# First norm in column blocks with filler products, a re-ordered second round, and modulation units moved to a later stage

## The chip, the cores and the metric

The kernel runs on the 8 cores of one Trainium2 chip. Each core computes the layer for all 1024 latent and 256 context tokens up to the mixer, and the rest for its own 128 latent tokens; nothing is exchanged between cores. The metric is the device time of the slowest core, in microseconds (us).

## The reference, cut to what matters

```
m_lat = split(silu(c) @ w_ada + b_ada, 9);  m_ctx = split(silu(c_ctx) @ w_ada + b_ada, 9)
ffn_sublayer(x, ...):                       # first and last sub-layer
    h = rmsnorm(x, g_pre) * (1 + scale) + shift
    a, b = split(h @ w_in)                  # 1024 -> 2 x 2816
    y = (silu(a) * b) @ w_out               # 2816 -> 1024
    return x + 0.5 * gate * rmsnorm(y, g_post)
h_lat, h_ctx = ffn_sublayer(x), ffn_sublayer(ctx)
a_lat, a_ctx = modulated norms of both; then latent attention and gated linear attention, w_out
h_lat = ffn_sublayer(h_lat + gate * rmsnorm(mixed))
```

`shift` and `scale` of the first sub-layer are the first two of the nine parts of `m`, so they come ahead of everything. Products are made at nearly f32 precision: each operand is split in a high and a low part (fp32r), and a product is three matmuls (`split3`, lines 61 to 63).

## The kernel before, in words

Each engine runs one list of instructions in order, written out by hand; semaphores tie them together. SyncE (SP) issues nearly all loads and stores in one order.

The start. `cond_spread` (line 325) spreads the two conditioning vectors over the partitions on TensorE. VectorE makes the 1024 scales (for latent and context, two columns) with `modulation` (line 358): one instruction over a [128, 1024] tile of `w_ada` gives 128 of them. TensorE makes the shifts (`shift_tensor`, line 336): the two conditioning columns are the weights, `w_shift` moves. Then ScalarE copies the two rows out (line 349), TensorE turns them into columns (line 344), and VectorE adds the bias (line 353). All of this is done for all 1024 columns before the first normalised operand is made. Loads run in the order written at lines 2857 on: four of eight scale tiles and four of eight shift tiles, two more scale tiles, the first 512 tokens, small constants, the rest.

The first norm (`n1_*`) comes in three parts q: 0 the first 512 latent tokens, 1 the 256 context tokens, 2 the other 512. ScalarE squares (line 620), TensorE sums by a product with ones (line 626), ScalarE takes the root (632, 633), VectorE scales (639), ScalarE makes the high part with the shift (647), VectorE the low part (653).

The first product (x by w_in) runs in H = 22 rounds. Rounds 0 and 1 are plain (`plain_rows`): tiles of 128 rows by two halves of tokens, named (round, tile), h. Rounds 2 to 21 use seven half-size products and sums of operands instead of eight products (`product`; VectorE's sums at line 1002, 716 and 675). The sums of token operands (`t_sum`, `t_high`, `t_low`) are made once, beside the plain rounds. B_LOWS is the count at which the last of them is split; SyncE's first modulation load waits for it and all later loads of the rounds stand behind.

`s_high` and `s_low` split weights (lines 726, 731) into a ring of slots. `times_plain`, `times` and `times_ctx` multiply silu(a) by b; results are stored to `u_op`. From round 2 on, each round has four slots at which VectorE makes one of the 80 remaining modulation units (`ada_unit`, line 358: load of 512 KB into the single buffer `ada_w`, one instruction of 1024 columns). The last one is made behind the rounds, with all gains (`ada_gains`).

The following stage is the product by `w_out` of the first sub-layer: operands s = 0, 1, ... are loaded into a ring of nine (`y_load`), split by ScalarE and VectorE (`y_high` 1273, `y_low` 1285 and 1288) and multiplied. `mixed()` writes the order of this and what is interleaved, as items placed behind step s.

`spare` (line 2029) already exists near the end of the kernel: it issues n products of ones by the identity into bank 5, and nothing reads them.

Of the kernel before, what the change touches and what calls it, by code (L numbers as in the profile page):

```python
# [21 lines left out]
P = 128  # L22
D = 1024
DK = D // P
# [4 lines left out]
FJ = FF // P  # L29
# [40 lines left out]
def build(nc, x_t, cond, cond_cols, w_shift, w_ada, b_ada, pre, post, f1_in, f1_out, f2_in, f2_out, w_ks, w_tm, w_ow,  # L70
          rope_wa, consts_d, mask_d, gnorm_d, w_qb, w_kvb, w_out, out):
    with ExitStack() as ctx:
# [40 lines left out]
        cond_all = [put("cond_latent", [P, D], F32, at=kb(24)), put("cond_context", [P, D], F32, at=cond_at)]  # L113
        cond_one = cond_all[1]
        cond_row = put("cond_row", [1, 2, D], F32, at=kb(8))
        cond_col = put("cond_col", [P, DK, 2], F32, at=kb(28))
        shift_w = [put(f"shift_w{k}", [P, D], F32, at=kb((48 if k < 4 else 164) + 4 * k)) for k in range(DK)]
        shift_rows = put("shift_rows", [2, D], F32, at=kb(16))
        ada_a_w = [put(f"ada_a_w{k}", [P, D], F32, at=kb((32, 36, 40, 44, 0, 4, 140, 144)[k])) for k in range(DK)]
# [20 lines left out]
        RING_AT = (120, 124, 128, 96, 100, 152)  # L140
# [148 lines left out]
        consts_in = sem("consts_in")  # L289
        CONSTS = 16 * 4  # L290
        filled = sem("filled")
        CONST_FILLS = 3
        ada_a_in = [sem(f"ada_a_in{i}") for i in range(DK // 2)]
        shift_in = [sem(f"shift_in{i}") for i in range(DK // 2)]
        ada_in = sem("ada_in")
        cond_in, cond_silu, ada_mul, gains_done = (sem(n) for n in ("cond_in", "cond_silu", "ada_mul", "gains_done"))
        shift_mm, shift_out, cond_mm = sem("shift_mm"), sem("shift_out"), sem("cond_mm")
# [4 lines left out]
        UNITS_C, LAST_UNIT = 3 * DK, len(UNITS) - 1  # L302

        def shift_load(sp, k):
            sp.dma_start(shift_w[k][:, :], w_shift[k]).then_inc(shift_in[k // 2], 16)
# [23 lines left out]
        def shift_tensor(pe, part):  # L329

            if part[0] == 0:
                pe.wait_ge(cond_silu, 1)
            for k in part:
                pe.wait_ge(shift_in[k // 2], 32)
                for i in range(2):
                    last = pe.matmul(bank[0:2, 2 + i, :], cond_col[:, k], shift_w[k][:, i * BANK:(i + 1) * BANK],
                                     start=(k == 0), stop=(k == DK - 1))
                last.then_inc(shift_mm, 1)

        def shift_turn(pe):  # L340
            pe.wait_ge(shift_out, 1)
            pe.wait_ge(consts_in, CONSTS)
            for k in range(DK):
                last = pe.transpose(bank[:, 1, 2 * k:2 * k + 2], shift_rows[:, k * P:(k + 1) * P], ident[0:2, 0:2])
            last.then_inc(shift_mm, 1)

        def shift_scalar(act):
            act.wait_ge(shift_mm, DK)
            act.activation(shift_rows[:, :], flat(bank[0:2, 2:4]), ACT.Copy).then_inc(shift_out, 1)

        def shift_vector(dve):
            dve.wait_ge(shift_mm, DK + 1)
            dve.tensor_tensor(mods[:, 0], bank[:, 1, 0:2 * DK].rearrange("p (k c) -> p k c", c=2), bada_sb[:, 0],
                              ALU.add).then_inc(gains_done, 1)
            dve.wait_ge(gains_done, 2)
# [5 lines left out]
        def ada_a_pair(dve, k):  # L361
            dve.wait_ge(ada_a_in[k // 2], 32)
            for c in range(2):
                if k == 0:
                    dve.wait_ge(cond_silu, 3 + 2 * c)
                for i in range(2):
                    done = 2 * k + 2 * c + i
                    if done >= 2:
                        dve.wait_ge(ada_mul, done - 1)
                    modulation(dve, mods[:, 1, k + i, c:c + 1], ada_a_w[k + i][:, :], cond_all[c][:, :], ada_a_junk[:, i])  # L370
# [2686 lines left out]
```

## Time and profile before

| | us |
|---|---|
| median of 3 runs | 1301.35 (1299.23 to 1306.17) |
| the profiled execution | 1299.92 |
| its span, slowest core (2) | 1298.1 |
| spans of all cores | 1288.8 to 1298.1 |

Mean granted clock is 0.988 to 0.994 of full on all cores. A row gives the start in us from the span's start and the duration; "idle before <-" names what ended the idle time of that engine. Matmul records overlap in the view, so the pace of matmuls is read from their starts or from the chain of waits, not from the durations.

### The profile page before, as it was taken

The numbers are of one execution on the slowest core, as the hardware profiler recorded it, in microseconds if no ns is written. First come the engines' busy times: TensorE is split into PE (matmuls) and PEld (weight loads), VectorE is DVE, ScalarE is ACT, GpSimd is POOL, SyncE is SP. The second block draws the span as 40 slices with busy tenths as digits, with TensorE's granted clock in tenths as the row PEclk, the third lists the DMA queues.
The fourth block names the chain that finished last, engine by engine and source line by source line (L and its number), as shares of the span: only waits on it lengthen the run. The fifth ranks groups of instructions, "written<-read, shape, count | busy, mean of one in ns | idle before, by whom it ended". The sixth has DMA issues, their size and how long they took to land.

```text
span 1298.1 us, 17404 instructions; the slowest of 8 cores (1288.8 to 1298.1 us)
## 1 busy us (share of the span) xinstructions
PE 1248.4 (96%) x6457; PEld 1032.6 (80%) x6457; DVE 913.9 (70%) x1358; ACT 541.3 (42%) x851; POOL 242.2 (19%) x363
## 2 busy tenths in 40 slices
PE   6999799999999999999899999999989999999998
PEld 1578688888888888888678888889778887688886
DVE  4668688887887887887856565888774342647986
ACT  2465222223223233223355454375564334446774
POOL 0035234333333343333300020000002100000000
PEclk9899899999999999999999999999999999999999
DMA  9801766765766756756888775488521000258792
GB/s 279 249 25 55 245 215 192 242 207 194 248 205 187 265 186 201 244 187 206 274 267 284 237 233 170 157 255 246 163 81 49 2 17 1 82 211 292 263 340 94
DMA packets 94134, 245.05 MB, mean 189 GB/s; under 512 B 11457, under 2 KB 25185, under 8 KB 91105
## 3 DMA queue, kind: packets, MB, share of 16 engines
q1 hardware_dynamic: 86306, 220.86, 53.1%
q0 software_dynamic: 7744, 23.08, 5.8%
q8 instruction: 52, 0.85, 0.3%
q14 instruction: 32, 0.26, 0.1%
HBM read 205.87 MB, written 38.03 MB: 188 GB/s over the span
## 4 chain that ended last, share of the span: by engine, by line
PE 75%; DVE 10%; DMA 9%; issue 3%; ACT 3%; SPq 1%; DVEq 0%; ACTq 0%
PE bank L61 21%; PE bank L62 21%; PE bank L63 21%; DMA ada_w<-in_w_ada 6%; DMA x<-in_x_t 2%; PE bank L626 2%; DVE ada_w L358 1%; PE bank L2000 1%; PE bank L2032 1%; DVE s_lo L731 1%; PE bank L2019 1%; PE bank L466 1%; DVE u_f L1002 1%; PE bank L1902 1%; PE bank L2008 1%
## 5 line engine op out<-in xcount | busy, mean ns | idle before, releaser
L61 PE MATMUL bank<-b_hi,s_hi 128*128 128x512 f32 x624 | 249.1, 399 | 10.7 <-DVE s_lo L731 8.3
L62 PE MATMUL bank<-b_lo,s_hi 128*128 128x512 f32 x624 | 245.3, 393 | 0.0
L63 PE MATMUL bank<-b_hi,s_lo 128*128 128x512 f32 x624 | 244.7, 392 | 0.0
L61 PEld LDWEIGHTS bank<-b_hi,s_hi 128*128 128x128 f32 x624 | 118.6, 190 | 38.5 <-DVE s_lo L731 13.4
L63 PEld LDWEIGHTS bank<-b_hi,s_lo 128*128 128x128 f32 x624 | 118.3, 190 | 25.4
L62 PEld LDWEIGHTS bank<-b_lo,s_hi 128*128 128x128 f32 x624 | 118.5, 190 | 23.6 <-issue 1.2
L61 PE MATMUL bank<-yu_hi,yw_hi 128*128 128x512 f32 x308 | 121.5, 394 | 8.2 <-DVE yu_lo L1288 7.0
L358 DVE CUSTOM_DVE_ANT_0 ada_w<-ada_w,cond_context 128x1024 f32<-128x1024 f32 x80 | 98.0, 1225 | 39.4 <-DMA ada_w<-in_w_ada 39.2
L62 PE MATMUL bank<-yu_lo,yw_hi 128*128 128x512 f32 x308 | 120.5, 391 | 0.0
L63 PE MATMUL bank<-yu_hi,yw_lo 128*128 128x512 f32 x308 | 120.3, 391 | 0.0
L904 POOL DMA_DIRECT2D w2s<-in_f_out x88 | 62.2, 711 | 237.6 <-DMA w_s<-w2s 157.3
L61 PE MATMUL bank<-bc_hi,s_hi 128*128 128x256 f32 x352 | 99.8, 283 | 0.0
L63 PE MATMUL bank<-bc_hi,s_lo 128*128 128x256 f32 x352 | 99.6, 283 | 0.0
L62 PE MATMUL bank<-bc_lo,s_hi 128*128 128x256 f32 x352 | 99.6, 283 | 0.0
L1285 DVE TENSOR_TENSOR yw_lo<-yw_raw,yw_hi 128x512 fp32r<-128x512 f32 x77 | 55.7, 724 | 58.2 <-ACT yw_hi L1273 57.9
L941 ACT ACTIVATE v<-v 128x512 f32<-128x512 f32 x40 | 25.3, 633 | 170.3 <-DVE v L1002 170.3
L726 ACT ACTIVATE s_hi<-comb 128x512 fp32r<-128x512 f32 x80 | 47.8, 623 | 96.2 <-PE bank L63 96.2
L731 DVE TENSOR_TENSOR s_lo<-comb,s_hi 128x512 fp32r<-128x512 f32 x80 | 54.7, 704 | 40.7 <-ACT s_hi L726 40.7
L1273 ACT ACTIVATE yw_hi<-yw_raw 128x512 fp32r<-128x512 f32 x77 | 48.5, 630 | 73.8 <-DMA yw_raw<-in_f_out 42.1
L61 PEld LDWEIGHTS bank<-yu_hi,yw_hi 128*128 128x128 f32 x308 | 58.2, 189 | 22.2 <-DVE yw_lo L1285 6.8
L2459 DVE TENSOR_TENSOR g_lo<-g_raw,g_hi 128x2048 fp32r<-128x2048 f32 (+1 forms) x42 | 72.2, 1777 | 1.1 <-ACT g_hi L2149 1.0
L726 ACT ACTIVATE s_hi<-w_raw 128x512 fp32r<-128x512 f32 x88 | 51.5, 621 | 42.5 <-PE bank L63 42.5
(346 smaller groups left out, 2798.2 us busy)
## 6 DMA issues: line engine op xcount, KB each, us to landing
ada_w<-in_w_ada SPq DMA_DIRECT2D x80, 512.0 KB, 4.4
w_raw<-in_f_in SPq DMA_DIRECT2D x44, 512.0 KB, 6.9
g_raw<-in_f_in SPq DMA_DIRECT2D x11, 2048.0 KB, 13.2
yu_raw<-u_op SPq DMA_DIRECT2D x77, 256.0 KB, 4.5
w2s<-in_f_out POOLq DMA_DIRECT2D x88, 128.0 KB, 3.8
w_s<-w2s POOLq DMA_DIRECT2D x44, 256.0 KB, 3.8
u_op<-v SPq DMA_DIRECT2D x44, 256.0 KB, 4.6
yw_raw<-w_s SPq DMA_DIRECT2D x44, 256.0 KB, 3.7
```

The source lines that it names most:

```text
L61: pe.matmul(acc, w[0], x[0], start=start, stop=False)
L62: pe.matmul(acc, w[0], x[1], start=False, stop=False)
L63: return pe.matmul(acc, w[1], x[0], start=False, stop=stop)
L358: dve.tensor_tensor_reduce(out=junk, in0=w, in1=by, scale=1.0, scalar=0.0, op0=ALU.mult, op1=ALU.add, accum_out=out).then_inc(ada_mul, 1)
L626: pe.matmul(acc, ones[:, :], n1_sq[:, i % 4, 0:acc.shape[-1]], start=k == 0, stop=k == DK - 1)\
L726: act.activation(s_hi[slot(g)][:, :, :], s_source(n, e), ACT.Copy).then_inc(s_hi_s, 1)
L731: dve.tensor_tensor(s_lo[slot(g)][:, :, :], s_source(n, e), s_hi[slot(g)][:, :, :].bitcast(F32), ALU.subtract)\
L904: pool.dma_start(w2s[:, a], f1_out[2 * p + a].rearrange("p (h m) -> p h m", h=2)[:, :, x * P:(x + 1) * P])\
L941: act.activation(v_block(b), v_block(b), ACT.Silu).then_inc(silu_s, 1)
L1273: act.activation(yw_hi[t][:, :], yw_raw[t][:, :], ACT.Copy).then_inc(s_hi_s, 1)
L1285: dve.tensor_tensor(yw_lo[t][:, :], yw_raw[t][:, :], yw_hi[t][:, :].bitcast(F32), ALU.subtract)\
L2459: return dve.tensor_tensor(dst, src, hi.bitcast(F32), ALU.subtract)
```

## The change

Four things are done.

1. Start. The shift weights are cut into four blocks of 256 columns (`shift_w`, 4 tiles of [128, 8, 256]), and each block goes through product, copy, turn and bias by itself. Scales are made one by one in the order `A_ORDER`, the latent ones ahead, and latent gains per group of columns. The first tokens are loaded behind the first two scale tiles. The first pair of plain blocks starts when the first two column groups of the operand are there, and the other blocks are made inside it (`beside=shifts`). `filler` products of ones by ones (128 columns) are put between.
2. Round 1. Block (1, 1), h = 0 moves from the end of the plain rounds to right behind (1, 0), h = 0. ScalarE copies bank 2 out for it. The context sums stand beside the later half of (1, 0), the sums of the other latent tokens behind (1, 1). The weight ring has two more slots for it.
3. The half h = 1 has a new order, and `times_plain(3)` and `silu` of the blocks move accordingly.
4. Modulation units: none in rounds 2 and 21 and none behind the rounds (71 slots in rounds 3 to 20). The nine others go into the following stage, at steps 5, 9, ..., 37, their loads one step behind.

```
-        UNIT_SLOTS = [(n, i) for n in range(2, FJ) for i in range(4) if (n, i) != (8, 0)]
-        UNIT_AT = {x: n for n, x in enumerate(UNIT_SLOTS[:len(UNITS)])}
+        UNIT_SLOTS = [(n, i) for n in range(3, FJ - 1) for i in range(4) if (n, i) != (9, 0)]
+        UNIT_AT = {x: n for n, x in enumerate(UNIT_SLOTS)}
+        UNITS_LATER = range(len(UNIT_SLOTS), len(UNITS))
...
+        def shift_tensor(pe, p):
+            if p == 0:
+                pe.wait_ge(cond_silu, 1)
+            if p >= 2:
+                pe.wait_ge(shift_done, p - 1)
+            pe.wait_ge(shift_in[p], 16)
             for k in range(DK):
+                last = pe.matmul(bank[0:2, 3 + p % 2, 0:2 * P], cond_col[:, k], shift_w[p][:, k], start=(k == 0),
+                                 stop=(k == DK - 1))
             last.then_inc(shift_mm, 1)
...
+        def shift_turn(pe, p):
+            if p == 0:
+                pe.wait_ge(mods_in, 48)
+            pe.wait_ge(shift_out, p + 1)
+            for j in range(2):
+                last = pe.transpose(shift_columns(p)[:, 2 * j:2 * j + 2], shift_rows[:, p % 2, j * P:(j + 1) * P], two[:, :])
+            last.then_inc(shift_turned, 1)
...
+        def filler(pe, n):
+            for _ in range(n):
+                pe.matmul(bank[:, 5, 0:P], ones[:, :], ones[:, :], start=True, stop=True)
...
         def x_load(sp, q):
...
+            if q == 2:
+                sp.wait_ge(shift_mm, 2)
...
         def first_tensor(pe):
+            def shifts(k):
+                if k % 2 == 0 or k == DK - 1:
+                    return
+                p = (k + 1) // 2
+                filler(pe, (0, 0, 12, 14)[p])
+                shift_tensor(pe, p)
+                filler(pe, 5)
+                shift_turn(pe, p)
+                filler(pe, 14)
+
             def context_sums(k):
+                if k >= 4:
+                    for j in range(2):
+                        n1_sum(pe, 1, 2 * (k - 4) + j)
...
+            plain_rows(pe, ((0, 0), (0, 1)), 0, beside=shifts)
+            plain_rows(pe, ((1, 0),), 0, beside=context_sums)
+            plain_rows(pe, ((1, 1),), 0)
+            for k in range(DK):
+                n1_sum(pe, 2, k)
+            pe.wait_ge(consts_in, 32)
             context_product(pe, 0, 0)
             context_product(pe, 0, 1)
             plain_rows(pe, ((0, 0), (1, 0)), 1)
             context_product(pe, 1, 0)
+            plain_rows(pe, ((1, 1),), 1)
+            context_product(pe, 1, 1)
             plain_rows(pe, ((0, 1),), 1)
-            plain_rows(pe, ((1, 1),), 1)
-            plain_rows(pe, ((1, 1),), 0)
-            context_product(pe, 1, 1)
...
+            for i, u in enumerate(UNITS_LATER):
+                at(5 + 4 * i, ("unit", u))
+                if u + 1 < len(UNITS):
+                    at(6 + 4 * i, ("unitl", u + 1))
...
         def _(sp):
             sp.dma_start(cond_col[:, :, :], cond_cols).then_inc(cond_in, 16)
             sp.dma_start(cond_row[:, :, :], cond.rearrange("(o c) d -> o c d", o=1)).then_inc(cond_in, 16)
+            ada_a_load(sp, 0)
+            ada_a_load(sp, 1)
             x_load(sp, 0)
+            ada_a_load(sp, 2)
+            ada_a_load(sp, 3)
+            for t, src in ((bada_sb, b_ada), (pre_sb, pre), (two, consts_d[0:2, 0:2])):
+                sp.dma_start(t[:], src).then_inc(mods_in, 16)
+            shift_load(sp, 0)
             w1_load(sp, 0)
+            shift_load(sp, 1)
+            for p in (2, 3):
+                ada_a_load(sp, 2 * p)
+                ada_a_load(sp, 2 * p + 1)
+                shift_load(sp, p)
             x_load(sp, 1)
             w1_load(sp, 1)
+            for t, src in ((post_sb, post), (const_sb, consts_d)):
+                sp.dma_start(t[:], src).then_inc(consts_in, 16)
             x_load(sp, 2)
...
         def _(pe):
             pe.wait_ge(filled, CONST_FILLS)
             cond_spread(pe)
+            filler(pe, 44)
             for k in range(DK):
                 n1_sum(pe, 0, k)
+            shift_tensor(pe, 0)
+            filler(pe, 5)
+            shift_turn(pe, 0)
+            filler(pe, 14)
             first_tensor(pe)
...
         ScalarE, start:
             n1_rooted(act, 0)
             s_high(act, 0, 0)
             s_high(act, 0, 2)
+            for p in range(PARTS):
+                shift_scalar(act, p)
+                for k in (2 * p, 2 * p + 1):
+                    n1_high(act, 0, k)
+                    if k in (1, 2):
+                        s_high(act, 0, 2 * k - 1)
             s_high(act, 1, 0)
             s_high(act, 1, 1)
+            act.wait_ge(p_mm, 2)
+            act.activation(v_block(3), bank[:, 2], ACT.Copy).then_inc(plain_copied, 1)
+            s_high(act, 1, 2)
+            s_high(act, 1, 3)
+            for k in range(DK):
                 n1_square(act, 1, k)
             n1_rooted(act, 1)
...
         VectorE, between the plain rounds and round 2:
             t_sum(dve, 3)
             times_plain(0)
+            times_plain(3)
             t_low(dve, 3)
             t_sum(dve, 4)
             t_sum(dve, 5)
             t_low(dve, 5)
             times_plain(1)
             s_low(dve, 2, 0)
+            s_low(dve, 2, 1)
+            for i in range(4):
+                s_sum(dve, 2, i)
+            s_low(dve, 2, 2)
             t_sum(dve, 6)
             t_low(dve, 6)
             times_plain(2)
             t_low(dve, 4)
```

## Rows read from the trace of the kernel before

**Rows 1.** The page's first part: busy time, share of the span, instructions

```profile
PE 1248.4 (96%) x6457; PEld 1032.6 (80%) x6457; DVE 913.9 (70%) x1358; ACT 541.3 (42%) x851; POOL 242.2 (19%) x363
```

**Rows 2.** Windows: stretch, us, busy per engine, granted clock, DMA share, GB/s

```profile
30.00:40.00 10.00, 10.00 (x19) 3.64 (x19) 5.02 (x10) 4.32 (x8) 0.00 (x0) 0.77 1.00 332
...
50.00:60.00 10.00, 10.00 (x34) 8.00 (x35) 8.60 (x14) 6.66 (x13) 0.00 (x0) 0.75 0.85 260
...
140.00:150.00 10.00, 7.97 (x24) 6.38 (x25) 5.61 (x9) 3.23 (x6) 4.41 (x6) 0.66 0.72 238
```

**Rows 3.** Waits of TensorE, 0 to 160 us: total, times, longest

```profile
PE bank L61 <- DVE s_lo L731: 7.2, 2, 6.4
```

**Rows 4.** Timeline of the start: start, duration, engine, line, tiles, count, idle before

```profile
3.14 7.16 PE L325 MATMUL bank<-cond_row,ones 1*128 1x512 f32 x8 [3.14 <-DMA cond_row<-in_cond]
...
8.16 1.23 DVE L358 CUSTOM_DVE_ANT_0 ada_a_junk<-ada_a_w,cond_latent 128x1024 f32<-128x1024 f32 x1 [8.16 <-DMA ada_a_w<-in_w_ada]
...
12.30 6.17 PE L336 MATMUL bank<-shift_w,cond_col 128*2 128x512 f32 x8 [2.00 <-DMA shift_w<-in_w_shift]
...
19.07 0.09 PEld L336 LDWEIGHTS bank<-shift_w,cond_col 128*2 128x2 f32 x2 [1.56 <-DMA shift_w<-in_w_shift]
...
28.84 2.19 ACT L620 ACTIVATE n_sq<-x 128x512 f32<-128x512 f32 x4 [16.11 <-DMA x<-in_x_t]
...
47.90 0.17 DVE L353 TENSOR_TENSOR mods<-bank,bada_sb 128x16 f32<-128x16 f32 x1 [3.18 <-PE bank L344]
...
49.77 0.76 PE L61 MATMUL bank<-b_hi,s_hi 128*128 128x512 f32 x1 [1.90 <-DVE b_lo L653]
```

**Rows 5.** The chain that ended last, 0 to 200 us: start, duration, what

```profile
39.15 6.97 PE bank L336 x16
...
59.99 0.23 PE bank L61
...
75.15 0.86 PE bank L626 x2
```

**Rows 6.** Timelines of TensorE, VectorE and SyncE, 61 to 146 us

```profile
61.87 1.89 PE L626 MATMUL bank<-n_sq,ones 128*128 128x256 f32 x8
...
78.71 0.68 PE L61 MATMUL bank<-bc_hi,s_hi 128*128 128x256 f32 x1
...
94.19 2.43 DVE L675 TENSOR_TENSOR t<-x,x 128x2048 f32<-128x2048 f32 x1
...
124.11 2.29 DVE L689 TENSOR_TENSOR b_lo<-t,b_hi 128x2048 fp32r<-128x2048 f32 x1
...
126.42 0.33 SPq L319 DMA_DIRECT2D ada_w<-in_w_ada  x1
...
139.38 0.69 DVE L1002 TENSOR_TENSOR v<-p_f,bank 128x512 f32<-128x512 f32 x1 [5.21 <-DMA u_op<-v]
...
142.03 0.79 PE L61 MATMUL bank<-b_hi,s_hi 128*128 128x512 f32 x1 [6.36 <-DVE s_lo L731]
...
145.65 1.38 DVE L358 CUSTOM_DVE_ANT_0 ada_w<-ada_w,cond_context 128x1024 f32<-128x1024 f32 x1 [3.07 <-DMA ada_w<-in_w_ada]
```

**Rows 7.** Timelines of VectorE and TensorE, 623 to 659 us

```profile
623.30 1.23 DVE L358 CUSTOM_DVE_ANT_0 ada_w<-ada_w,cond_context 128x1024 f32<-128x1024 f32 x1 [3.87 <-DMA ada_w<-in_w_ada]
...
631.47 0.50 PE L61 MATMUL bank<-yu_hi,yw_hi 128*128 128x512 f32 x1 [1.19 <-DVE gt_f L1002]
...
638.75 0.77 PE L61 MATMUL bank<-yu_hi,yw_hi 128*128 128x512 f32 x1 [3.58 <-DVE yu_lo L1288]
...
658.30 0.47 PE L61 MATMUL bank<-yu_hi,yw_hi 128*128 128x512 f32 x1 [1.37 <-DVE yu_lo L1288]
```

**Rows 8.** TensorE's groups by shape, whole span: busy, mean ns, idle before

```profile
L2032 PE MATMUL bank<-const_sb,ones 128*128 128x128 f32 x124 | 14.4, 275 | 0.0
```

**Rows 9.** Timeline of TensorE, 1185 to 1200 us

```profile
1187.28 9.09 PE L2032 MATMUL bank<-const_sb,ones 128*128 128x128 f32 x80
```

**Rows 10.** Windows again, in the following stage

```profile
680.00:690.00 10.00, 10.00 (x46) 8.28 (x45) 6.14 (x10) 5.91 (x10) 0.00 (x0) 1.00 0.99 331
```

More of the change, by code:

```diff
@@ L111, in kb @@
             return arena + n * 1024
-        cond_all = [put("cond_latent", [P, D], F32, at=kb(24)), put("cond_context", [P, D], F32, at=cond_at)]
+        cond_all = [put("cond_latent", [P, D], F32, at=kb(88)), put("cond_context", [P, D], F32, at=cond_at)]
         cond_one = cond_all[1]
         cond_row = put("cond_row", [1, 2, D], F32, at=kb(8))
[L116 to L119, printed above, removed]
+        cond_col = put("cond_col", [P, DK, 2], F32, at=kb(92))
+        two = put("two", [2, 2], F32, at=kb(92) + 64)
+        shift_rows = put("shift_rows", [2, 2, 2 * P], F32, at=kb(93))
+        PARTS = DK // 2
+        shift_w = [put(f"shift_w{p}", [P, DK, 2 * P], F32, at=kb((156, 172, 180, 188)[p])) for p in range(PARTS)]
+        ada_a_w = [put(f"ada_a_w{k}", [P, D], F32, at=kb(32 + 4 * k)) for k in range(DK)]
         ada_a_junk = put("ada_a_junk", [P, 2, D], F32, at=kb(64))
@@ L327, in cond_spread @@
                 last.then_inc(cond_mm, 1)
-        def shift_tensor(pe, part):
-            if part[0] == 0:
+        def shift_tensor(pe, p):
+            if p == 0:
                 pe.wait_ge(cond_silu, 1)
[L333 to L338, printed above, removed]
@@ L345, in shift_turn, with shift_columns @@
             last.then_inc(shift_mm, 1)
[L347 to L355, printed above, removed]
+        def shift_columns(p):
+            return bank[:, 3 + p % 2, 2 * P:2 * P + 4]
@@ new lines, in shift_turn, with shift_scalar @@
+        def shift_turn(pe, p):
[5 more added lines that the diff above has]
+            last.then_inc(shift_turned, 1)
+        def shift_scalar(act, p):
+            act.wait_ge(shift_mm, p + 1)
+            if p >= 2:
+                act.wait_ge(shift_turned, p - 1)
+            act.activation(shift_rows[:, p % 2], bank[0:2, 3 + p % 2, 0:2 * P], ACT.Copy).then_inc(shift_out, 1)
@@ L359, in modulation, with ada_a_sum, latent_gains @@
                                      accum_out=out).then_inc(ada_mul, 1)
-        def ada_a_pair(dve, k):
-            dve.wait_ge(ada_a_in[k // 2], 32)
[L363 to L370, printed above, removed]
+        A_ORDER = ((0, 0), (1, 0), (0, 1), (1, 1), (2, 0), (3, 0), (2, 1), (3, 1), (4, 0), (5, 0), (4, 1), (5, 1),
+                   (6, 0), (7, 0), (6, 1), (7, 1))
+        def ada_a_sum(dve, k, c):
+            at = A_ORDER.index((k, c))
+            dve.wait_ge(cond_silu, 3 + 2 * c)
+            dve.wait_ge(ada_a_in[k // 2], 32)
+            before = [i for i, x in enumerate(A_ORDER[:at]) if (x[0] == k if c else x[0] == k - 2 and x[1] == 0)]
+            if before:
+                dve.wait_ge(ada_mul, before[-1] + 1)
+            modulation(dve, mods[:, 1, k, c:c + 1], ada_a_w[k][:, :], cond_all[c][:, :],
+                       ada_a_w[k][:, :] if c else ada_a_junk[:, k % 2])
+        def latent_gains(dve, k0, k1):
+            if k0 == 0:
+                dve.wait_ge(mods_in, 48)
+            dve.wait_ge(ada_mul, A_ORDER.index((k1 - 1, 0)) + 1)
+            link(dve, "dve", dve.tensor_tensor(mods[:, 1, k0:k1, 0:1], mods[:, 1, k0:k1, 0:1], bada_sb[:, 1, k0:k1, 0:1],
+                                               ALU.add))
+            link(dve, "dve", dve.scalar_tensor_tensor(out=gain_pre[:, 0, k0:k1, 0:1], in0=mods[:, 1, k0:k1, 0:1],
+                                                      scalar=1.0, in1=pre_sb[:, 0, k0:k1, 0:1], op0=ALU.add,
+                                                      op1=ALU.mult))
         def cond_latent_again(act):
@@ L879, in u_store @@
             elif b == 2:
-                sp.wait_ge(uo_s, done + 3)
+                sp.wait_ge(uo_s, done + (3 if n > 1 else 4))
                 row(2, v_block(2), 2)
@@ L1076, in first_vector @@
             t_sum(dve, 5)
-            for i in range(4):
-                s_sum(dve, 2, i)
             t_low(dve, 5)
```

184 lines of the change are left out of this document (84 added, 100 removed).

## The prediction

> **What bounds the kernel now.** I read the page first, then windows of 10 us, TensorE's waits, the timelines where it waits, and the chain. TensorE is busy 96% of the 1298.1 us [rows 1]. Nearly all it loses lies in the first 160 us: DMA engines at share 1.00 while it has little to do, and granted clocks of 0.77, 0.75 and 0.66 where it restarts [rows 2]. The longest wait on VectorE there is one of 6.4 us [rows 3]. In the start the first tokens land at 28.84, the first real product is at 49.77, and the clock is back at the 2.4 GHz level from 55 on: a 512-column product takes 0.43 us before, 0.23 after. One pair of blocks (8 x 2 x 3 products) ends at 61.87, when the context sums start [rows 4, 5, 6]. I call that moment T. The second loss is at 136 to 142: VectorE waits 5.21 us for a store [rows 6]. The third is at 631 to 658, where three waits of 1.19, 3.58 and 1.37 us stand around the last modulation units [rows 7]. Everything else is bound by TensorE, so a change counts by what it does to these three places.
>
> **Part 1, the start (until T).** Loads. The first MB is there at 8.16 and 7.34 MB at 28.84 [rows 4], so 0.304 MB per us. In the new order the first tokens (3.15 MB) land at 15.1, shift block 0 (5.3 MB) at 22.1, the first weights at 25.6, shift blocks 1, 2, 3 at 29.0, 35.9 and 42.8. If loads alone bound it, T would be much earlier. They don't: TensorE's own queue is now longer than that.
>
> Price of a filler. Line 2032 is the same instruction (ones, 128 columns of f32 into bank 5) under the name spare. The code issues 5+9+8+10+16+14 = 62 of them and the trace has 124 records [rows 8], so each is two records. 80 records go from 1187.28 to 1196.2 [rows 9], 0.112 us a record, 0.223 us a filler at the high clock. The new start has 44 + (5+14) + (5+14) + (12+5+14) + (14+5+14) = 146 fillers, 32.6 us. They are in TensorE's queue, in order, so each is paid whether or not anything has to be bridged.
>
> The queue, step by step. cond_spread ends at 3.14 + 7.16 = 10.3 [rows 4]. 44 fillers: the clock of the records is at the 1.2 GHz level there (the shift products after 12.30 take 6.17 us for 8 records, those at 19.07 3.59 us for 8 [rows 4]); if it rises as then, about 5 us on, 11.4 fillers run at double price and 32.6 at 0.223: end 22.7 (20.1 if it is high at once). 8 norm sums at 0.86, two records each [rows 5]: 29.6. Their squares run behind the landing at 15.1 and are ready for them. Then four times: shift products, 16 records of 256 columns at half of 6.97/16 [rows 5] = 3.5; 5 fillers 1.1; two turns 0.25; 14 fillers 3.1: 7.95 together, and 12 products of the pair, 2.75 [rows 5]. That is 4 x 10.7 = 42.8. Fillers ahead of blocks 2 and 3: 26 x 0.223 = 5.8. T is at 29.6 + 42.8 + 5.8 = 78.2, against 61.87: **+16.3 us**.
>
> Is another engine later than this queue? VectorE's first eight sums (1.2 us each [rows 4]) and gains end near 24, the norm's root near 31. After a turn the way over VectorE and ScalarE to the first product took 47.90 to 49.77 [rows 4], 1.9 us; 14 fillers cover it with 1.2 us too much, four times. The last shift block lands at 42.8 and is asked for at 66. The load of the second tokens now waits on SyncE for shift product 1 (44), and the third round's weights stand behind it; both are wanted after T, so this costs nothing. ScalarE waits for T itself in its queue (the copy out of bank 2), with the context squares behind it; that is in part 2. So nothing adds, and nothing shrinks the sum. What the early norm and the column blocks gain is spent on fillers: without them T would be near 46.
>
> What fillers give: the pair at the high clock from its first product. Before, its first 12 products took 0.2 us more each, 2.4 us; that is in the sum already. The Trainium skill (TensorE: Matmul & The Clock Gate, "What's actually happening") says that the low clock is the default and sustained activity releases it, which speaks for fillers; the trace agrees, with 0.43 turning into 0.23 us a product. By the rule they are worth those 2.4 us, against 32.6 us of queue.
>
> **Part 2, T to the third round.** TensorE's work is the same. The context sums go beside the later half of one block, then all of (1,1), then the last norm's sums: these end 14.3 + 6.9 = 21.2 after T, where they ended 78.71 - 61.87 = 16.8 after it [rows 6]. From the last sum's end (79.3) to VectorE's first difference it took 14.9 us, so that starts at T + 36.1 (was T + 32.3). Its chain to the last split took 32.2 us to 126.4 [rows 6]; two splits (1.2 us) have moved ahead of it and its waits for ScalarE are as long by my count (5.0 for 5.1 us): 31. The last split is at T + 67.1, was T + 64.5: +2.6. TensorE waits about 4 us at the third round's first context product, which needs that chain, where it had 0.5. The store that VectorE then waits for is behind the same loads on SyncE's queue (modulation weights, w_raw): 139.38 - 126.4 = 13 us as before [rows 6]. So the product of 142.03 is at T + 82.7 instead of T + 80.2. Without the units of round 2 VectorE doesn't wait until 145.65 for ada_w [rows 6]; TensorE had only 0.9 us of idle time behind that. **+1.6 us** (bounds: -5, were the store 6 us faster without the second unit load, to +5, were the 4 us wait to cost a second stretch at the low clock).
>
> **Part 3, units moved behind the round loop.** Unit count and price stay (80 at 1.15 us). In the last round VectorE is late: 3.87 us waiting for ada_w and three units of 1.15 [rows 7] stand between it and the sums that TensorE needs. Gone, it reaches the context product 5.4 us earlier (limited by TensorE's last product of the round). The waits of 1.19 and 3.58 vanish, and with them about 5 us at the low clock, worth 2.5. Late next: operand 8 of the following stage, whose load waits for the last stores; it moves by the same 5.4 us. So TensorE, at 650, waits there 3 us, and the gain is 658.30 - 652.9 = 5.4, less up to 2 for a restart at the low clock: **-4.5 us** (-8 to 0). The nine units then share a stage with DMA at 0.99 [rows 10]: 0.52 MB each, 1.7 us of DMA, per four steps of 2.73 us. Operands there are ready 5 to 15 us early, 7 us of it are eaten, so I cost this at nothing; if that cover is gone, each of four loads adds 1.7 us.
>
> **Sum.** The profiled run took 1299.9. 1299.9 + 16.3 + 1.6 - 4.5 = 1313.3. It lies 1.4 below the median of 1301.35, so the forecast is **1314.5**. Its own range is 1306 to 1321.
>
> **Rivals.**
> A. The fillers hide behind loads, the start is bound by DMA. For it: share 1.00 from 30 to 40 [rows 2]. Against: the last shift block lands at 42.8 and the queue asks at 66. Then T = 42.8 + 7.95 + 2.75 = 53.5, 24.7 earlier than forecast: 1290, faster. It decides if all that TensorE does ahead of block 3 takes under 43 us, which needs fillers under 0.01 us or not executed.
> B. A filler costs one record, not two (ones against ones). T = 78.2 - 16.3 = 62: 1298. For it: the lengths 44, 5, 14 would then just fit the gaps (5 us to the first tokens, 1.6 us of chain). Against: 124 records for 62 spare calls, and each norm sum is two records [rows 5, 8].
> C. The shift products (two columns of weights) let the clock fall, so what follows each runs at the low level: four stretches of some 5 us, 2.5 each, +10: 1324. For it: the first product at 49.77 ran low, 3.7 us after the last shift product. Against: 16 shift records ran at 0.436 in a row [rows 5].
> D. The unit loads starve the saturated stage: the gain of part 3 is given back, 1319.
>
> **How the numbers follow.** Forecast 0.56, A 0.13, B 0.11, C 0.12, D 0.08. Faster by over 0.5% (under 1295; 0.5% is about what a measurement of this kernel can tell): A and little else, 0.15. Within 0.5% (1295 to 1308): B and the low edge of the forecast, 0.14. Slower: 0.71. The range leaves out A and the top of C: 1297 to 1323.
>
> **What would show it.** Right: 292 filler records, some 0.112 us apart, making up 33 us before the first context sum; TensorE without idle time from 3 to about 78; the first norm's root near 31; first product near 37; the context product of round 2 waiting about 4 us; waits of 1.19 and 3.58 near the end of the last round gone, one of about 3 us at operand 8. Wrong: one record a filler, T below 70, granted clock under 0.9 between 25 and 78, or a wait on ada_w or yw_raw in the stage after the rounds.

## The result, and the profile after

The changed kernel takes 1312.25 us in the median of 5 runs (1309.93 to 1313.94), the kernel before 1301.35: a ratio of 1.0077, 95% interval 1.0054 to 1.0099. It is 11 us slower, 2 us under the forecast of 1314.5. The profiled execution took 1312.25, and its slowest core (7) has a span of 1310.5. Executions in a second, slower state, in which the cores of one die show a lower granted clock, are left out of all ratios and of the figures of the experiments below.

First the page of the changed kernel, parts 1 and 4:

```profile
PE 1275.5 (97%) x6781; PEld 1067.3 (81%) x6781; DVE 914.5 (70%) x1367; ACT 541.9 (41%) x855; POOL 247.3 (19%) x363
...
PE bank L61 23%; PE bank L62 22%; PE bank L63 22%; DMA ada_w<-in_w_ada 4%; PE bank L370 3%; PE bank L658 1%; PE bank L2041 1%; PE bank L340 1%; PE bank L2073 1%; DVE yw_lo L1320 1%; DVE yu_lo L1323 1%; PE bank L2060 1%; PE bank L496 1%; DVE ada_w L373 1%; PE bank L1943 1%
```

TensorE is busy for 27 us more than in [rows 1] and its share rises from 96 to 97%: a higher busy share in a slower kernel. Line 370, the filler, holds 3% of the chain that ended last. The groups by shape count it:

```profile
L370 PE MATMUL bank<-ones 128*128 128x128 f32 x292 | 38.1, 292 | 0.0
```

292 records for 146 fillers, two each, as in [rows 8]. The timelines of TensorE, ScalarE and VectorE in the changed kernel, core 7 (start, duration, engine, line, tiles, count, idle before):

```profile
4.57 7.16 PE L329 MATMUL bank<-cond_row,ones 1*128 1x512 f32 x8 [4.57 <-DMA cond_row<-in_cond]
11.66 12.92 PE L370 MATMUL bank<-ones 128*128 128x128 f32 x88
...
17.02 2.19 ACT L652 ACTIVATE n_sq<-x 128x512 f32<-128x512 f32 x4 [2.86 <-DMA x<-in_x_t]
...
24.42 7.03 PE L658 MATMUL bank<-n_sq,ones 128*128 128x512 f32 x16
31.38 3.62 PE L340 MATMUL bank<-shift_w,cond_col 128*2 128x256 f32 x16
31.49 0.69 ACT L664 ACTIVATE n_r<-bank,eps 128x512 f32<-128x512 f32 x1 [2.75 <-PE bank L658]
...
34.93 1.38 PE L370 MATMUL bank<-ones 128*128 128x128 f32 x10
...
36.45 3.39 PE L370 MATMUL bank<-ones 128*128 128x128 f32 x28
...
75.80 0.16 DVE L364 TENSOR_TENSOR mods<-bank,bada_sb 128x4 f32<-128x4 f32 x1 [7.79 <-PE bank L353]
...
81.88 0.60 ACT L2957 ACTIVATE v<-bank 128x512 f32<-128x512 f32 x1 [3.51 <-PE bank L63]
...
150.06 0.58 PE L61 MATMUL bank<-bc_hi,s_hi 128*128 128x256 f32 x1 [4.91 <-DVE v L1059]
...
159.71 0.69 DVE L1040 TENSOR_TENSOR v<-p_f,bank 128x512 f32<-128x512 f32 x1 [4.45 <-DMA u_op<-v]
...
162.36 0.50 PE L61 MATMUL bank<-b_hi,s_hi 128*128 128x512 f32 x1 [1.91 <-DVE s_lo L765]
...
666.87 0.47 PE L61 MATMUL bank<-yu_hi,yw_hi 128*128 128x512 f32 x1 [1.52 <-DVE yu_lo L1323]
```

The rows of line 370 up to 81.9 carry no "idle before": TensorE is never idle there, and it is TensorE that the others wait for. The first squares are made from 17.02 on, but their sums start only at 24.42, behind 88 filler records. VectorE stands idle 7.79 us for a turn (75.80). The copy out of bank 2 at 81.88 is released by the last product of the pair, so T is 81.8, where it was 61.87 on core 2 [rows 6]. At 150.06 stands the new wait for the context product. The rows before are of core 2 and these are of core 7. On core 2 the waits for `s_lo` from 100 to 220 us fall from 7.9 us in all, 6.36 of them at 142.03 [rows 6], to 1.2; on core 7 from 7.6 to the 1.91 at 162.36. The 3.58 of [rows 7] is gone: the longest wait of core 2 from 600 to 860 us is now 1.4.

Windows of the changed kernel (stretch, us, busy per engine, granted clock, DMA share, GB/s), beside [rows 2]:

```profile
30.00:40.00 10.00, 10.00 (x62) 6.55 (x61) 4.67 (x8) 4.58 (x8) 0.00 (x0) 1.00 0.99 289
...
50.00:60.00 10.00, 10.00 (x62) 7.11 (x61) 7.43 (x14) 0.02 (x1) 0.00 (x0) 1.00 0.97 290
60.00:70.00 10.00, 10.00 (x76) 9.35 (x77) 5.60 (x11) 1.69 (x3) 0.00 (x0) 1.00 0.08 32
70.00:80.00 10.00, 10.00 (x68) 7.30 (x67) 3.41 (x6) 2.75 (x5) 0.00 (x0) 1.00 0.00 0
...
140.00:150.00 10.00, 5.15 (x23) 3.94 (x21) 8.02 (x6) 5.23 (x5) 5.68 (x7) 0.87 0.16 52
150.00:160.00 10.00, 9.94 (x47) 9.06 (x48) 5.24 (x9) 1.12 (x2) 4.11 (x5) 0.79 0.86 250
```

The clock is 1.00 where it was 0.77 and 0.75. The loads are all but done at 60, and from 60 to 80 the DMA engines carry next to nothing (share 0.08, then 0.00) while TensorE works through fillers and the products between them. The fillers keep the clock high, and the kernel loses time by them.

**How the runs are compared below.** One core's trace has its own scatter (spans of one execution differ by 9 us). So each kernel is read at three places on all eight cores and the medians are compared: T, the start of the stage by `w_out` (its first product, y0), and the span. They are worked out from the timelines, T as the first context sum less the products of (1,0) ahead of it (3.3 us in the new order, 2.1 in e9 and e11, whose sums stand two steps into (1,0), and nothing in the kernel before, e3 and e10). "T to y0" and "w_out stage" are differences of the medians of T, of y0 and of the first product behind the stage. Two executions of the same code differed by 1.4 to 2 us in such a median (T of the changed kernel and of the one with its units back; the moved units alone, twice). The last column is steadier: it is the median span of the cores, taken in every execution of the kernel (4 to 10, and 11 to 25 of the kernel before), and of these the median again. e1 to e4 ran on one chip, e5 to e8 on a second and e9 to e11 on a third, and the kernel before, repeated on each, has 1293.2, 1293.6 and 1292.0.

| kernel | T | T to y0 | w_out stage | span, traced execution | span, all executions |
|---|---|---|---|---|---|
| before | 61.2 | 563.3 | 219.0 | 1292.1 | 1293.2, 1293.6, 1292.0 |
| changed | 81.2 | 560.6 | 214.3 | 1304.9 | 1304.9 |
| e1, no filler | 66.9 | 562.1 | 216.0 | 1293.9 | 1296.1 |
| e2, without the first 44 | 78.0 | 559.7 | 217.1 | 1303.8 | 1305.4 |
| e3, before + units moved | 62.2 | 559.8 | 213.9 | 1284.8 | 1285.5 |
| e4, every filler twice | 113.2 | 562.2 | 215.6 | 1339.9 | 1340.1 |
| e5, product ahead | 60.7 | 562.3 | 215.1 | 1286.8 | 1288.3 |
| e6, e5 + 22 fillers | 61.4 | 560.7 | 215.5 | 1286.3 | 1286.2 |
| e7, changed, units back | 79.8 | 567.8 | 218.9 | 1315.2 | 1314.0 |
| e8, e3 + new order | 62.4 | 562.3 | 215.7 | 1289.2 | 1290.1 |
| e9, e5 + old order | 59.9 | 557.5 | 214.9 | 1281.7 | 1284.0 |
| e10, e3 again | 60.1 | 559.1 | 214.9 | 1282.8 | 1282.8 |
| e11, e9 + 22 fillers | 59.9 | 557.6 | 213.5 | 1279.8 | 1279.8 |

### The profile page after: what moved, and what is told of

Read it like the earlier page. It is cut to its first block, busy times and chain, and to the rows that moved or that the text cites. A ratio compares the mean times of both kernels' runs of the same rounds, so it can differ in the third digit from the quotient of the medians.

```text
span 1310.5 us, 18080 instructions; the slowest of 8 cores (1300.3 to 1310.5 us)
## 1 busy us (share of the span) xinstructions
PE 1275.5 (97%) x6781; PEld 1067.3 (81%) x6781; DVE 914.5 (70%) x1367; ACT 541.9 (41%) x855; POOL 247.3 (19%) x363
## 4 chain that ended last, share of the span: by engine, by line
PE 82%; DVE 7%; DMA 6%; ACT 3%; issue 2%; SPq 1%; DVEq 0%; ACTq 0%
PE bank L61 23%; PE bank L62 22%; PE bank L63 22%; DMA ada_w<-in_w_ada 4%; PE bank L370 3%; PE bank L658 1%; PE bank L2041 1%; PE bank L340 1%; PE bank L2073 1%; DVE yw_lo L1320 1%; DVE yu_lo L1323 1%; PE bank L2060 1%; PE bank L496 1%; DVE ada_w L373 1%; PE bank L1943 1%
## 5 line engine op out<-in xcount | busy, mean ns | idle before, releaser
L61 PE MATMUL bank<-b_hi,s_hi 128*128 128x512 f32 x624 | 245.0, 393 | 1.9 <-DVE s_lo L765 1.9
L944 POOL DMA_DIRECT2D w2s<-in_f_out x88 | 62.2, 711 | 264.1 <-DMA w_s<-w2s 159.9
L61 PEld LDWEIGHTS bank<-bc_hi,s_hi 128*128 128x128 f32 x352 | 68.3, 194 | 7.2 <-DVE v L1059 5.3
```

The lines of the kernel that those rows point to most:

```text
L61: pe.matmul(acc, w[0], x[0], start=start, stop=False)
L944: pool.dma_start(w2s[:, a], f1_out[2 * p + a].rearrange("p (h m) -> p h m", h=2)[:, :, x * P:(x + 1) * P])\
```

## The experiments

### What the fillers cost: none, twice, and without the first 44

```
 def filler(pe, n):
-    for _ in range(n):
+    for _ in range(0 * n):      # e1;  2 * n in e4
```

> The kernel after with none of the 146 fillers. Theory Q (TensorE's queue pays each filler, but without them part of the time is waits and low clock): sums start at 17.7 when the first tokens have landed and are squared, run at the low level for some 5 us, end near 27; each of four column blocks costs 3.6 (shift products) + 0.9 (copy, turn) + 1.9 (bias, high, low part) + 2.8 (products) = 9.2 us; the first pair of blocks ends near 64 where the kernel after had 81. So 18 us less: 1294 us. Rival A (loads bound the start): pair ends near 54, 1284 us. Rival C (without fillers the clock falls after every wait): each block costs 2.5 us more, pair ends near 74, 1304 us. Rival P (each filler gives back its full length): 33 us less, 1279 us.

Measured: median 1308.05 (9 runs, 1300.21 to 1314.42), ratio 1.004 (1.0011 to 1.0069), profiled execution 1302.16. T is 66.9, 14.3 earlier than in the changed kernel; the span is 11.0 shorter in the traces and 8.8 over all executions. The forecast of 18 us missed: T comes 3 later than theory Q had it, and 3.3 to 5.5 of the 14.3 us come back behind T, for which the traces show no single wait. Theory P, the full 33, is out. Timeline of e1, core 4:

```profile
17.94 9.77 PE L658 MATMUL bank<-n_sq,ones 128*128 128x512 f32 x16 [6.35 <-ACT n_sq L652]
27.63 3.62 PE L340 MATMUL bank<-shift_w,cond_col 128*2 128x256 f32 x16
...
33.94 0.76 PE L61 MATMUL bank<-b_hi,s_hi 128*128 128x512 f32 x1 [1.89 <-DVE b_lo L685]
...
38.26 3.62 PE L340 MATMUL bank<-shift_w,cond_col 128*2 128x256 f32 x16
...
54.27 0.77 PE L61 MATMUL bank<-b_hi,s_hi 128*128 128x512 f32 x1 [2.55 <-DVE b_lo L685]
...
58.64 3.62 PE L340 MATMUL bank<-shift_w,cond_col 128*2 128x256 f32 x16
```

Two windows of that core (columns as above) show the granted clock at its lower level behind two of the waits:

```profile
34.00:36.00 2.00, 2.00 (x5) 1.61 (x6) 2.00 (x4) 0.14 (x1) 0.00 (x0) 0.50 1.06 332
...
54.00:56.00 2.00, 1.73 (x4) 1.47 (x5) 2.00 (x5) 0.00 (x0) 0.00 (x0) 0.50 1.02 288
```

TensorE's waits in e1 on that core, 0 to 100 us (total, times, longest):

```profile
PE bank L61 <- DVE b_lo L685: 8.0, 4, 2.5
PE bank L658 <- ACT n_sq L652: 6.4, 1, 6.4
...
PE bank L353 <- ACT shift_rows L360: 1.9, 4, 0.6
```

No wait for a shift load: the DMA engines do not bound this start, and rival A's 54 is not reached even with no filler at all. What is left is the handoff, 2.5 us of idle time four times (8.0 + 1.9), and the low clock: the sums take 9.77 instead of 7.03, the first twelve products 4.32 (33.94 to 38.26) and the third twelve 4.37 (54.27 to 58.64) instead of 2.75. (The granted clock reads 1.00 during those sums; their low level is read from the pace of their records, 0.85 us a record up to 23.2 and 0.43 after.) So the fillers, 37.2 us in the chain of the changed kernel, stand against 9.9 us of handoffs, 6.4 us of waiting for the squares and 5.9 us of low clock on this core: 15.0 us too many, where T shows 14.3.

> The kernel after with each filler issued twice (292 instead of 146). Theory Q (a filler is two records of 0.112 us in TensorE's queue and nothing hides it): 146 x 0.223 = 32.6 us more, 1345 us. Rival B (one record, 0.112 us): 16 us more, 1328 us.

Measured: 1346.68 (1345.19 to 1347.69), ratio 1.0367 (1.0347 to 1.0388). The profiled execution is 32.9 us, the median 34.4, above the changed kernel: 0.225 and 0.236 us for each of 146 more fillers. T moved by 32.0. The first run of fillers is now a row of 176 records, and nothing swallows them. That settles rival B (0.112 a filler would give 16 us) and A.

```
-            filler(pe, 44)
```

> The kernel after without the 44 fillers ahead of the norm's sums, the other 102 kept. Theory Q: the sums can't start before the tokens are squared, 17.7 instead of 24.4, and run their first 5 us at the low level: 6.7 - 2.6 = 4 us less, 1308 us. Rival P (each filler gives back its full length): 12.8 us less, 1299.5 us.

Measured: 1313.33 (1311.26 to 1325.32), ratio 1.0127 (1.0066 to 1.0188); T is 3.2 earlier, where 4 was expected, but the end is not: the span is 1.1 shorter in the traces and 0.5 longer over all executions. Nothing is gained, and where the 3.2 us go behind T stays open. Timeline of e2, core 3:

```profile
18.48 10.10 PE L658 MATMUL bank<-n_sq,ones 128*128 128x512 f32 x16 [6.30 <-ACT n_sq L652]
```

The sums start 5.9 before those of core 7 of the changed kernel, but take 10.10 instead of 7.03: the low clock takes back 3.1. The 44 fillers cost 12.8 us of queue, of which the gap up to the squares covers about half, and the clock pays another quarter.

### What the moved units are worth: alone, and taken back

```
-        UNIT_SLOTS = [(n, i) for n in range(2, FJ) for i in range(4) if (n, i) != (8, 0)]
+        UNIT_SLOTS = [(n, i) for n in range(3, FJ - 1) for i in range(4) if (n, i) != (9, 0)]
+                at(5 + 4 * i, ("unit", u))        # the other nine, in the stage by w_out
```

> The kernel before with the modulation units placed as in the kernel after and nothing else changed: none in round 2 and in the last round, nine in the following stage. Theory Q: the waits of 3.6 us on yu_lo at the end of the rounds go, and one of round 2's, as the medians over the cores of both traces have it (4.7 us less in the stage after the rounds, about 1 in round 2): 1296 us. Rival (the stage's gain belongs to the new start, or the units starve the stage that has DMA share 0.99): 1301 us, no change.

> The kernel before with the moved units alone, once more, beside the candidates on the same chip. Expected as measured before: median of spans 1285, ratio 0.995.

Measured: e3 1292.66, ratio 0.9953 (0.9924 to 0.9983), span 7.3 shorter than before (7.7 over all executions); e10, the same kernel on another chip, 1292.88, 0.9942 (0.9914 to 0.997), span 9.3 shorter (9.2). Not 4.5: about half of it comes before y0. TensorE's waits from 100 to 220 us, core 7, before:

```profile
PE bank L61 <- DVE s_lo L731: 7.6, 5, 2.4
PE bank L61 <- DVE v L1068: 0.3, 1, 0.3
```

VectorE, which makes `s_lo`, stands there before two of these waits for a modulation load:

```profile
142.39 1.23 DVE L358 CUSTOM_DVE_ANT_0 ada_w<-ada_w,cond_context 128x1024 f32<-128x1024 f32 x1 [5.25 <-DMA ada_w<-in_w_ada]
...
155.40 1.23 DVE L358 CUSTOM_DVE_ANT_0 ada_w<-ada_w,cond_context 128x1024 f32<-128x1024 f32 x1 [2.00 <-DMA ada_w<-in_w_ada]
```

TensorE's waits with the moved units alone (e3), the same core:

```profile
PE bank L61 <- DVE s_lo L732: 1.1, 1, 1.1
PE bank L61 <- DVE v L1069: 0.2, 1, 0.2
```

On core 2, from which I predicted, this loss looks like one wait behind a store (6.4 of 7.2 us [rows 3]), and moving units does nothing to it: e3 still shows 5.6 there. On cores 3, 4 and 7 it is five waits of at most 2.4 us each; in e3, another execution, cores 3 and 7 keep one of 1.3 and 1.1, core 4 has one of 5.0. Over the eight cores the median total of `s_lo` falls from 7.0 us to 3.3 (e10: 3.5). This median lies between two groups: in e3 and in e10 four cores have 1.1 to 2.0 us and four still have 5.0 to 6.5, in e3 one wait behind the store.

> The changed kernel with the modulation units where they were before (80 units in rounds 2 to 21 and one behind the rounds); start and second round as changed. Theory (moving the units is worth 3.5 us before the following stage begins and 3.7 us in it, whatever the start): T as in the changed kernel (81), the time from T to the following stage 560.6 + 3.5 = 564, the end 7 us later, time near 1319.5. Rival O (the 2.7 us gained between T and the following stage in the changed kernel are the new order of the second round's): only the part in the following stage comes back, time near 1316. The prediction's own terms: 1312.3 + 4.5 = 1316.8.

Measured: 1319.47 (1317.99 to 1320.42), ratio 1.0125 (1.0092 to 1.0157); 7.2 us above the changed kernel, T to y0 7.2 longer, the stage by `w_out` 4.6 longer, span 10.3 longer (9.1 over all executions). The total was expected at 1319.5; the part before y0 is twice what I expected. The waits of core 7 in e7 hold both losses, that of the new order and that of the units:

```profile
PE bank L61 <- DVE v L1058: 4.7, 1, 4.7
PE bank L61 <- DVE s_lo L764: 4.1, 3, 2.9
```

### What the new order costs

In e8 the kernel before gets the moved units and the new order of the plain rounds, but keeps its start:

```
-            plain_rows(pe, ((1, 0),), 0, beside=later_sums)
+            plain_rows(pe, ((1, 0),), 0, beside=context_sums)
+            plain_rows(pe, ((1, 1),), 0)
...
-            plain_rows(pe, ((0, 1),), 1)
             plain_rows(pe, ((1, 1),), 1)
-            plain_rows(pe, ((1, 1),), 0)
             context_product(pe, 1, 1)
+            plain_rows(pe, ((0, 1),), 1)
```

> The kernel before with the new order of the plain rounds (block (1,1) behind (1,0), context sums late, two more ring slots) and the moved units, but with its own start: whole shifts, no fillers. Theory (the order costs about 1 us, the units give 7): T 61.2, from T to the following stage 560.6, time within 1 us of the kernel with the moved units alone (ratio about 0.995). The prediction's term for the order: 1.6 us later than with the moved units alone. Rival O (the order gives the 2.7 us): 3 us earlier than with the moved units alone, ratio 0.993.

Measured: 1297.76, ratio 0.9979 (0.9955 to 1.0004), against 0.9953 and 0.9942 for the units alone; span 4.4 longer than e3. The two ran on different chips; against the kernel before on its own chip e8 is 3.5 shorter over all executions and e3 7.7, which makes 4.2. The waits of e8, core 7, 100 to 220 us:

```profile
PE bank L61 <- DVE v L1017: 4.9, 1, 4.9
PE bank L61 <- DVE s_lo L734: 0.2, 1, 0.2
```

This is the context product of round 2, 4.7 to 5.0 us on all eight cores, where the old order has 0.2 to 0.6. The waits for `s_lo` shrink beside it, in the median from 3.3 to 0.5, so the new wait is hidden in part. What is left is 2.5 us from T to y0. VectorE's first product behind the store shows the same: as a mean over the cores it starts 74.3 us after T in e3 and 77.0 in e8. The other 1.8 of the 4.4 us stand in the stage by `w_out` and are not shown to be the order's: as a mean over the cores that stage takes 214.9 us in e3 and 214.8 in e8. Rival O (the order gives time) is out. The changed kernel's start costs the rest: 1304.9 - 1289.2 = 15.7 us at the end, from 18.8 at T; 1.7 come back before y0 and 1.4 in the next stage. By the spans of e1 the fillers are 11.0 of these 15.7; the other 4.7 (about 6 over all executions) are lost by the start in column blocks without any filler, against the old one.

### A start that needs no bridging

The idle time between a shift product and its use can be filled with the next shift product, 3.6 us of work that must be done anyway:

```
-                filler(pe, (0, 0, 12, 14)[p])
-                shift_tensor(pe, p)
-                filler(pe, 5)
                 shift_turn(pe, p)
-                filler(pe, 14)
+                if p + 1 < PARTS:
+                    shift_tensor(pe, p + 1)
```

with `shift_tensor(0)`, `shift_turn(0)`, `shift_tensor(1)` ahead of the pair.

> The changed kernel without any filler, and with the product of shift block p+1 issued before the pair of plain products that uses block p, so that TensorE has 3.6 us of shift product to do while ScalarE and VectorE carry block p through copy, turn, bias and split (2.3 us of idle time before each of four pairs without fillers). Theory (handoffs, not loads, made T late once the fillers were gone): T = 67 minus three handoffs of 2.3 and about 2.5 of low clock behind them = 58, median of the cores' spans 1294 - 9 = 1285, time near 1292, ratio near 0.993. Rival L (loads or VectorE's scales arrive at the pace of 10 us a block that was seen without fillers): T stays at 65 to 67, time near 1300. Rival C (without fillers the clock stays low after the shift products): 3 to 5 us of the gain are lost, time near 1296.

> As the kernel before it in this list, with 22 fillers (some 6.3 us) between the conditioning spread (ends near 11.6) and the first norm sums (ready near 17.9), the only place where TensorE has nothing else to do. Theory (a filler that fits into a real gap costs nothing and keeps the clock high): the sixteen records of the norm sums take 7.0 us instead of 9.8, T and the end come 2.8 us earlier than without them, time near 1289. Rival F (a filler in a gap gives nothing, as what follows waits for VectorE's gains and the root anyway): the same time as without them within 1 us. Rival Q (they delay the sums by some us): 1 to 2 us later.

Measured: e5 1296.96 (9 runs), ratio 0.9964 (0.9935 to 0.9993); e6 1293.98 (10 runs), 0.9953 (0.9927 to 0.9978). T fell from 66.9 to 60.7 and 61.4; I had expected 58 for e5 and 2.8 less for e6. Timeline of e5, core 0:

```profile
18.07 8.97 PE L658 MATMUL bank<-n_sq,ones 128*128 128x512 f32 x16 [6.31 <-ACT n_sq L652]
...
31.32 3.62 PE L340 MATMUL bank<-shift_w,cond_col 128*2 128x256 f32 x16
37.81 0.28 PE L353 MATMUL bank<-two,shift_rows 2*128 2x2 f32 x2
38.46 3.61 PE L340 MATMUL bank<-shift_w,cond_col 128*2 128x256 f32 x16 [0.37 <-DMA shift_w<-in_w_shift]
...
46.67 3.61 PE L340 MATMUL bank<-shift_w,cond_col 128*2 128x256 f32 x16 [1.40 <-DMA shift_w<-in_w_shift]
...
56.06 0.79 PE L61 MATMUL bank<-b_hi,s_hi 128*128 128x512 f32 x1 [2.62 <-DVE b_lo L685]
```

and of e6, core 0:

```profile
10.11 7.70 PE L370 MATMUL bank<-ones 128*128 128x128 f32 x44
17.64 7.03 PE L658 MATMUL bank<-n_sq,ones 128*128 128x512 f32 x16
...
30.23 3.62 PE L340 MATMUL bank<-shift_w,cond_col 128*2 128x256 f32 x16 [1.20 <-DMA shift_w<-in_w_shift]
...
38.10 3.61 PE L340 MATMUL bank<-shift_w,cond_col 128*2 128x256 f32 x16 [1.10 <-DMA shift_w<-in_w_shift]
...
54.97 0.50 PE L61 MATMUL bank<-b_hi,s_hi 128*128 128x512 f32 x1 [3.11 <-DVE b_lo L685]
```

The idle time of the first two handoffs is gone, the third has up to 1.4 us left on the other cores, and the last one has no product left to cover it (2.6 to 3.1). The 22 fillers lie in a real gap and do what they are for: the sums go from 8.97 to 7.03 us. But the next thing is then late, the shift blocks (1.20 and 1.10 us for a load), and on four cores the shift product behind that wait runs at the low clock, as here on core 1:

```profile
32.64 5.22 PE L340 MATMUL bank<-shift_w,cond_col 128*2 128x256 f32 x16 [2.12 <-DMA shift_w<-in_w_shift]
```

So T does not move in these two traces. Waiting for the loads is rival A's limit, met only once the queue is short. The end does move: over all executions the span of e6 is 2.1 us shorter than that of e5, and the median time 3.0. Theory F (nothing gained within 1 us) is not borne out, though one trace of each does not show where the gain lies.

With the old order of the plain rounds:

> A candidate for the best: column blocks with the shift product one ahead, no fillers, units moved, but the order of the plain rounds of the kernel before. Theory (the new order costs 4.4 us at the end, by the medians of spans 1289.2 against 1284.8; the start with the product ahead ends 1.5 us sooner than that of before): median of spans 1286.8 - 4.4 = 1282.4, time near 1292, ratio near 0.993 and below that of the moved units alone. Rival G (the early end of the start is given back, as loads and VectorE's chain set the third round): the same as the moved units alone, spans 1285, ratio 0.995.

> The first kernel of this list with 22 fillers between the conditioning spread and the first norm sums. Theory (the sums run at the high clock, 7.0 us for 9.0, but the next shift blocks are then waited for, 1.2 and 1.1 us): within 1 us of the kernel without them. Rival: 2 us sooner, if the loads are no limit with the old order.

Measured on one chip, beside e10 at 0.9942: e9 1290.34, ratio 0.9935 (0.9916 to 0.9954); e11 1286.55 (1285.42 to 1288.35), ratio 0.9904 (0.9886 to 0.9923). e11 is the fastest of all, about 1% (12 us) under the kernel before. Its traced span is 1.9 us under that of e9 though T is the same. The traced execution of e9 is the shortest of its six; over all executions e11 is 4.2 us under e9, and the longest of e11 (1281.2) is under the shortest of e9 (1281.7). So my "within 1 us" missed: as in e6, 22 fillers in the one real gap gain 2 to 4 us at the end. Where stays open (in the traces 0.1 lie between T and y0 and 1.4 in the next stage, far from the fillers). e9 and e10 are not told apart: e9's span is 1.1 shorter in the traces and 1.2 longer over all executions, so rival G, that the start with the product ahead gives nothing beside the moved units, still stands for e9. Returning to the old order took 5.1 us off e5's span in the traces, and 2.7 over all executions, each taken against the kernel before on its own chip.

## Why the prediction was right or wrong

Read along the path before, e3, e8, changed, the three terms measured -7.3, +4.4 and +15.7, sum 12.8. The prediction had -4.5, +1.6 and +16.3, sum 13.4. The sign and the sum stood. Two of the terms were mis-sized, by 2.8 us each and in opposite directions, so that the sum fits this well is luck.

**Part 1, +16.3.** The mechanism held: 292 records, no idle time, T set by TensorE's own queue, the root at 31.49 as forecast, the first product 2 us later than forecast. T itself came 20.0 later, 3.7 more. Core 7, with 20.3 from its old T to its new one, shows where 4.0 of them lie. First, 1.4: I began the queue at 3.14, the time at which core 2 starts the conditioning spread [rows 4]; core 7 starts at 4.57 (4.69 in its trace of before). In the old start that did not matter, as loads set what followed; in a queue without idle time it counts in full. Second, 2.2: a filler costs 0.223 within a long run, but 28 records behind a turn take 3.32 us in the chain and not 3.1, ten take 1.31 and not 1.1, and the first 88 take 12.85 and not 12.4. Third, 0.4: core 7 had its old T at 61.48 and not at 61.87. Of the 20 us, 3 to 4 came back later, which I had not forecast; by its effect on the end, 15.7, the term was right within the scatter. Core 4 bears the first point out: it alone starts at 2.95, and its T is 78.8, where the others have 80.9 to 81.8. A small slip of the sum: by its own terms the last shift block is asked for at 78.2 - 10.7 = 67.5 and not at 66; nothing hangs on it. The load times were short too: in e5 and e6, where TensorE comes early enough to wait for them, shift blocks 1, 2 and 3 are there at 30.1 to 32.6, 37.6 to 39.7 and 45.0 to 46.7, where I had 29.0, 35.9 and 42.8; in the changed kernel this costs nothing. "Without them T would be near 46" was wrong: e1 has 66.9, and the start in column blocks without fillers is slower than the old one (61.2). I had left out the handoffs (9.9 us), the low clock (6 us), and that TensorE must wait for the squares at 17.9, 6.4 us.

**Part 2, +1.6.** The wait of about 4 us at the context product is there (4.4 to 4.9), and the store's wait behind it (4.45 for 5.21). What failed is the step that let nearly all of it hide: I compared two moments of core 2 (T + 82.7 for T + 80.2), both set by the store. On half of the cores the wait for `s_lo` under which the new one was to disappear is no longer than 1.1 to 1.5 us once the units of round 2 are gone (e3), so there most of the 4.9 us shows (e8); on the other half it replaces a wait of 5 to 6. The term measured 4.4 at the end, within the bound of +5; 2.5 of it lie before y0, close to what the comparison gave.

**Part 3, -4.5.** The waits of 1.19 and 3.58 went, and smaller ones (1.52 at 666.87) came; the one of about 3 us at operand 8 did not. The stage by `w_out` is 4.7 us shorter. But I priced the units of round 2 at 0.9 us at most (2.5 us between the two moments of part 2 became +1.6), by "TensorE had only 0.9 us of idle time behind that". That was read on core 2. Over the cores the median wait there fell by 3.7 us (7.0 to 3.3), which with the 4.7 of the stage makes 8.4 for a measured -7.3 (-9.3 again, 10.3 taken back in the changed kernel), inside the bound of -8 only for the first. Rival D fell: the stage is shorter, not longer. One of my signs of being wrong did come, a wait for `ada_w` in this stage, but TensorE lost only 0.49 us behind it (core 7):

```profile
681.38 1.23 DVE L373 CUSTOM_DVE_ANT_0 ada_w<-ada_w,cond_context 128x1024 f32<-128x1024 f32 x1 [3.92 <-DMA ada_w<-in_w_ada]
...
683.97 0.47 PE L61 MATMUL bank<-yu_hi,yw_hi 128*128 128x512 f32 x1 [0.49 <-DVE yu_lo L1323]
```

**The rivals.** A and B fell with e4 and with the count of records. C fell too: no product behind a shift block ran at the low clock in the changed kernel. In the kernel without fillers one to three of the four blocks restart at the low clock, depending on the core (e1; two on core 4).

**The clock.** In the changed kernel the granted clock is 1.00 from 20 to 80, where e1 falls to 0.50 twice (core 4). Up to about 17 it reads 1.00 too, but the pace of the records shows the low level: 88 take 12.85 us, for 9.9 at 0.112 each; the prediction had 12.4. The Trainium skill (TensorE: Matmul & The Clock Gate, "What's actually happening") says that a busy engine gets 2.4 GHz; the trace agrees (granted clock 1.00 while TensorE is never idle), and e1 gives what the low clock costs: 5.9 us, against 37.2 of fillers. Why a filler is dear stands in the Trainium skill (FP8 and Floating Point Precision, "TensorE Precision Notes"): true FP32 takes four passes through the array. The trace agrees with it: 0.223 us for 128 columns, four times the 0.056 that the Trainium skill gives for a bf16 product of 128 columns (TensorE: Matmul & The Clock Gate, "Wait — 56ns, not 53.3ns?").

## What to carry to other kernels

A product that only bridges a wait is paid in full by everything queued behind it: put real work there first (the next block's product), then fill at most what is left of a gap in which the engine has nothing else to do (22 fillers there gained 2 to 4 us, 146 cost 9 to 11), and look at what load is late next. A gain that needs an idle stretch as its cover and another change that removes this stretch cannot be priced one by one. Before a wait is priced from the slowest core, look at the same wait on the others: here one wait of 6.4 us behind a store on core 2 was five short ones on three other cores, on core 7 behind modulation loads.

## What the runs showed of the hardware

The restart clock did not follow from the idle time alone: the first product after 2.62 us idle took 0.79 us in e5, the one after 3.11 us took 0.50 in e6, and in e11 one after 3.13 us took 0.80. In e5 alone the last of the four restarts, after 3.10 to 3.14 us, took 0.50 on three cores and 0.79 or 0.80 on four. The timeline of e11, core 4:

```profile
54.85 0.80 PE L61 MATMUL bank<-b_hi,s_hi 128*128 128x512 f32 x1 [3.13 <-DVE b_lo L685]
```

The conditioning spread, eight records in a row with a contraction over one partition, took 7.16 us in every kernel, and where a gap of 6 us followed it, the next work began at the low level (sums of 9.77 us in e1, 8.97 in e5, for 7.03). The start of that first product differs between cores and executions, 2.84 to 5.29, on the same code, and in a kernel without idle time in its start this is part of the result.
